# A transformer layer on eight cores: the first steps take their weights by casting loads, and the setup is put in another order

## What was changed

In steps 0 to 2 (gu: 0 to 3) a weight block comes straight from the float32 input by a casting load that GpSimd issues into the ring slot. In the last of these, SyncE stores the slot to DRAM in bf16, and later steps load that copy as before. Only modulation blocks 0 to 3 are loaded at first; the bias tables move behind projection group 11, the gates and the second modulation half into the late part. The sample's gates are computed there too, from the same blocks, and kept in DRAM (gS). GpSimd's stores and loads are issued group by group instead of in one run per step, and the tail loads no w_ada.

```diff
+KEEP = {"Wi": 2, "Wo": 2, "Wd": 2, "gu": 3}
+ADA_BLOCKS = (0, 1, 2, 3, 4, 5, 10, 11, 6, 7, 8, 9)
+FIRST_SLOTS = ((1, 0), (F5, 1), (2, 2), (0, 3), (4, 1), (5, 0), (6, 3), (3, 2))
+FIRST_AFTER = {7: ("Wi", 0, 4), 11: ("Wi", 0, 5), 19: ("Wi", 0, 6), 27: ("Wi", 0, 3), 31: ("ada", 4), 35: ("ada", 5), 39: ("ada", 6), 43: ("ada", 7)}
+ADA_SLOTS = (0, 1, 2, 3, 1, 0, 3, 2, 1, 0, 3, 2)
...
-        for n in range(12):
-            put(("ada", n), n % 4)
-        for key, slot in self.first_weights():
-            put(key, slot)
+        for n in range(4):
+            put(("ada", n), ADA_SLOTS[n])
+        for cb, slot in FIRST_SLOTS:
+            put(("Wi", 0, cb), slot)
+        for n in range(4, 12):
+            put(("ada", n), ADA_SLOTS[n])
...
+    def direct(self, key):
+
+        return key[1] != "S" and key[1] <= KEEP[key[0]]
+
+    def kept(self, key):
+
+        return key[0] != "ada" and key[1] == KEEP[key[0]] and (key[0] != "Wi" or key[2] != 5)
+
+    def slot_free(self, w, key):
+
+        before = self.before[key]
+        if before is not None:
+            w.wait_ge(*self.m.at("w used", before))
+            if self.kept(before):
+                w.wait_ge(*self.m.at("kept", before))
 
...
-        d = [21, self.x_time(i, X_LAST[6]) if more else 0, 23, self.x_time(i, X_LAST[3]) if more else 0, 24, 25]
+        d = [21, self.x_time(i, X_LAST[6]) if more else 0, 23, self.x_time(i, X_LAST[3]) if more else 0, 27, 31]
...
     def tensor_program(self, pe, w):
         self.pe_setup(pe, w)
-        self.pe_gates(pe, w, "P", 8, 128)
         for kind in "FO":
             for p in range(4):
                 self.pe_norm_pair(pe, w, f"{kind}0", p, 4 + p % 2)
         for x in range(X_COUNT):
             self.pe_group(pe, w, 0, x)
+            if x == 11:
+                self.pe_bias_tables(pe, w)
         for k in range(N_SEG):
             self.pe_late(pe, w, -1, k)
+            if k % 3 == 2:
+                self.pe_ada(pe, w, k // 3)
         for i in range(NS):
             self.pe_step(pe, w, i)
-        self.pe_gates(pe, w, "S", 12, 64)
         for p in range(4):
...
-    def pool_w_ada(self, pool, w, n, block):
-        m = self.m
-        before = self.before["ada", n]
-        if before is not None:
-            w.wait_ge(*m.at("w used", before))
-        slot = self.place["ada", n]
-        pool.dma_start(out=self.w_view(slot), in_=self.w_ada[:, block * 512:(block + 1) * 512].rearrange("(k p) c -> p k c", p=128)).then_inc(*m.landed(f"dma_ada{slot}", ("w", ("ada", n))))
+    def pool_w_ada(self, pool, w, n):
+        m, slot, block = self.m, self.place["ada", n], ADA_BLOCKS[n]
+        self.slot_free(w, ("ada", n))
+        pool.dma_start(out=self.w_view(slot), in_=self.w_ada[:, block * 512:(block + 1) * 512].rearrange("(k p) c -> p k c", p=128)).then_inc(*m.landed(f"dma_cast{slot}", ("w", ("ada", n))))
+
+    def pool_weights(self, pool, w, key):
+
+        m = self.m
+        if key[0] == "ada":
+            return self.pool_w_ada(pool, w, key[1])
+        kind, i, b = key
+        slot = self.place[key]
+        self.slot_free(w, key)
+        if kind == "gu":
+            view, cut = self.w_view(slot), slice(b * 256, (b + 1) * 256)
+            pool.dma_start(out=view[:, :, 0:256], in_=self.wg[:, cut].rearrange("(k p) c -> p k c", p=128)).then_inc(*m.landed(f"dma_cast{slot}"))
+            pool.dma_start(out=view[:, :, 256:512], in_=self.wu[:, cut].rearrange("(k p) c -> p k c", p=128)).then_inc(*m.landed(f"dma_cast{slot}", ("w", key)))
+            return
+        if kind == "Wd":
+            half, (k0, k1) = b // 3, WD_BLOCKS[b % 3]
+            src, nk = self.wd[k0 * 128:k1 * 128, half * 512:(half + 1) * 512], k1 - k0
+        else:
+            b = 5 if kind == "Wi" and b == F5 else b
+            src, nk = (self.w_in if kind == "Wi" else self.w_out)[:, b * 512:(b + 1) * 512], 8
+        pool.dma_start(out=self.w_view(slot, nk), in_=src.rearrange("(k p) c -> p k c", p=128)).then_inc(*m.landed(f"dma_cast{slot}", ("w", key)))
 
...
+    def pool_step(self, pool, w, i):
+        m, x = self.m, i + 1
+        more = x < NS
+        for key, slot in self.attention_weights(i, KV):
+            if self.direct(key):
+                self.pool_weights(pool, w, key)
+        if i == 0:
+            self.pool_chunk_store(pool, w, 0)
+            self.pool_own_rows(pool, w, 0)
+        for g in range(self.filled[i]):
+            for key, slot in self.loads_behind(i, g):
+                if self.direct(key):
+                    self.pool_weights(pool, w, key)
+            self.pool_group(pool, w, x, g)
+        loads = [(t, key) for t, key, slot in self.dense_weights(i) if self.direct(key)]
+        if more:
+            for g in range(self.filled[i], self.gap_end(i)):
+                self.pool_due(pool, w, loads, self.x_time(i, g))
+                self.pool_group(pool, w, x, g)
+        for j in range(22):
+            self.pool_due(pool, w, loads, 1 + j)
+            if more:
+                for g in self.ff_groups(i, j):
+                    self.pool_due(pool, w, loads, self.x_time(i, g))
+                    self.pool_group(pool, w, x, g)
+        for k in range(N_SEG):
+            self.pool_late(pool, w, i, k)
+            self.pool_due(pool, w, loads, 23 + k)
+        if more:
+            self.pool_chunk_store(pool, w, x)
+        for s in range(4):
+            w.wait_ge(*m.at("res2", f"O{i}", 1, s))
+            pool.dma_start(out=self.y[i, s * 128:(s + 1) * 128, :], in_=self.xo[:, s, :]).then_inc(*m.landed(f"dma_y{s}", ("y stored", i, s)))
+        if more:
+            self.pool_own_rows(pool, w, x)
 
...
     def gpsimd_program(self, pool, w):
         m = self.m
-        for cb in (1, 5, 0, 2, 4, 6, 3):
-            pool.dma_start(out=self.Wi[cb], in_=self.w_in[:, cb * 512:(cb + 1) * 512].rearrange("(k p) c -> p k c", p=128)).then_inc(*m.landed(f"dma_Wi{cb}", ("Wi", cb)))
+        for n in range(4):
+            self.pool_w_ada(pool, w, n)
         pool.memset(self.qS[:].rearrange("p m h t -> p (m h t)"), 0.0).then_inc(*m.inc("pool_setup", ("qS zero",)))
         w.wait_ge(*m.at("urs"))
-        pool.dma_start(out=self.urd[:], in_=self.et[0:4, 2, 0:384]).then_inc(*m.landed("dma_urd", ("urd",)))
-        for n, block in enumerate((0, 1, 2, 3, 6, 7, 8, 9, 4, 5, 10, 11)):
-            self.pool_w_ada(pool, w, n, block)
-        self.pool_x_rows(pool, w, 0)
-        self.pool_x_stores(pool, w, 0)
-        self.pool_own_rows(pool, w, 0)
-        self.pool_x_rows(pool, w, 1)
-        for c in range(2):
-            pool.dma_start(out=self.Wo[c], in_=self.w_out[:, c * 512:(c + 1) * 512].rearrange("(k p) c -> p k c", p=128)).then_inc(*m.landed(f"dma_Wo{c}", ("Wo", c)))
-        for gb in range(11):
-            cut = slice(gb * 256, (gb + 1) * 256)
-            pool.dma_start(out=self.Wgu[gb][:, :, 0:256], in_=self.wg[:, cut].rearrange("(k p) c -> p k c", p=128)).then_inc(*m.landed(f"dma_Wgu{gb}"))
-            pool.dma_start(out=self.Wgu[gb][:, :, 256:512], in_=self.wu[:, cut].rearrange("(k p) c -> p k c", p=128)).then_inc(*m.landed(f"dma_Wgu{gb}", ("Wgu", gb)))
-        for half in range(2):
-            for bi, (k0, k1) in enumerate(WD_BLOCKS):
-                src = self.wd[k0 * 128:k1 * 128, half * 512:(half + 1) * 512].rearrange("(k p) c -> p k c", p=128)
-                pool.dma_start(out=self.Wd[half][:, k0:k1, :], in_=src).then_inc(*m.landed(f"dma_Wd{half}{bi}", ("Wd", half, bi)))
-        self.pool_chunk_store(pool, w, 0)
+        pool.dma_start(out=self.urd[:], in_=self.urs).then_inc(*m.landed("dma_urd", ("urd",)))
+        for cb, slot in FIRST_SLOTS[0:4]:
+            self.pool_weights(pool, w, ("Wi", 0, cb))
+        for x in range(X_COUNT):
+            if x in FIRST_AFTER:
+                self.pool_weights(pool, w, FIRST_AFTER[x])
+            self.pool_group(pool, w, 0, x)
+        for k in range(N_SEG):
+            self.pool_late(pool, w, -1, k)
+            if k % 3 == 2 and k < 12:
+                self.pool_w_ada(pool, w, 8 + k // 3)
         for i in range(NS):
-            x = i + 1
-            if x < NS:
-                self.pool_x_stores(pool, w, x)
-            if x + 1 < NS:
-                self.pool_x_rows(pool, w, x + 1)
-            if x < NS:
-                self.pool_chunk_store(pool, w, x)
-            for s in range(4):
-                w.wait_ge(*m.at("res2", f"O{i}", 1, s))
-                pool.dma_start(out=self.y[i, s * 128:(s + 1) * 128, :], in_=self.xo[:, s, :]).then_inc(*m.landed(f"dma_y{s}", ("y stored", i, s)))
-            if x < NS:
-                self.pool_own_rows(pool, w, x)
+            self.pool_step(pool, w, i)
...
-        for n, block in enumerate((4, 5, 10, 11)):
-            self.pool_w_ada(pool, w, 12 + n, block)
+        for which, gate in ((0, self.gate1b), (1, self.gate2b)):
+            w.wait_ge(*m.at("res1" if which == 0 else "res2", f"O{NS - 1}", 1, 3))
+            w.wait_ge(*m.at("gS", 2 * which + 1))
```

(166 more changed lines are left out.)

191 lines of the change are left out of this document (91 added, 100 removed).

## The computation

```python
mod = jnp.einsum('bd,de->be', jax.nn.silu(c), w_ada) + b_ada
shift1, scale1, gate1, shift2, scale2, gate2 = jnp.split(mod[:, None, :], 6, axis=-1)
h = rms_norm(x, g_norm1) * (1.0 + scale1) + shift1
z = jnp.einsum('bld,de->ble', h, w_in)              # D 1024 -> 3584: seven blocks of 512
qa, ka, va, qr, kr, vr, gr = jnp.split(z, SPLITS, axis=-1)
...                                                 # differential attention (bias by distance) and retention
x = x + gate1 * jnp.einsum('ble,ed->bld', o, w_out)
h2 = rms_norm(x, g_norm2) * (1.0 + scale2) + shift2
ff = jax.nn.silu(jnp.einsum('bld,df->blf', h2, w_ff_gate)) * jnp.einsum('bld,df->blf', h2, w_ff_up)
x = x + gate2 * jnp.einsum('blf,fd->bld', ff, w_ff_down)     # 2816 -> 1024
```

## The kernel as it stood

| | |
|---|---|
| time, median of 3 | 4053.09 us (4052.34 to 4469.93) |
| profiled execution's own time | 4036.59 us |
| its span, slowest core (of 3999.8 to 4034.1) | 4034.1 us |
| PE busy | 3317.3 us (82%) |
| ACT, DVE, POOL busy | 1931.7, 1323.8, 345.5 us |
| DMA moved | 522.32 MB, mean 129 GB/s |
| hardware queue, software queue | 334.66 MB, 183.80 MB |

### Profiler output for the unedited kernel

The page is one execution under the profiler, slowest core; times in us unless marked ns, Lnnn a source line. Parts: engine busy times, 40 slices in busy tenths (PEclk is TensorE's granted clock), DMA queues, the critical chain, the costliest instruction groups (busy, mean ns, idle before and its releaser), DMA issues.

```text
span 4034.1 us, 60630 instructions; the slowest of 8 cores (3999.8 to 4034.1 us)
## 1 busy us (share of the span) xinstructions
PE 3317.3 (82%) x20862; PEld 1372.1 (34%) x20862; DVE 1323.8 (33%) x2654; ACT 1931.7 (48%) x2979; POOL 345.5 (9%) x548
## 2 busy tenths in 40 slices
PE   0474629888989898998899989999899999998655
PEld 0332214333443343334333443334333342224233
DVE  0043224344344434352434443333333331013121
ACT  0043413265246415752577347772677617982132
POOL 1022101100100010010011001100001000000000
PEclk9586669999999999999999999999999999999866
DMA  9835994632544265234534344424434243213536
GB/s 117 143 102 151 127 127 144 187 127 80 172 149 146 66 189 189 84 101 133 186 115 109 126 140 166 106 89 170 158 101 112 69 164 104 61 55 136 149 100 225
DMA packets 243909, 522.32 MB, mean 129 GB/s; under 512 B 38788, under 2 KB 180299, under 8 KB 214944
## 3 DMA queue, kind: packets, MB, share of 16 engines
q1 hardware_dynamic: 129504, 334.66, 25.3%
q0 software_dynamic: 114112, 183.80, 20.7%
HBM read 514.40 MB, written 86.78 MB: 149 GB/s over the span
## 4 chain that ended last, share of the span: by engine, by line
PE 68%; DMA 9%; ACT 8%; issue 6%; DVE 5%; another core or an unknown queue 3%; POOL 1%; SPq 0%; DVEq 0%; ACTq 0%; POOLq 0%
PE psall L847 12%; PE psall L704 12%; PE psall L830 8%; PE psall L1020 7%; PE psall L1024 7%; PE psall L1041 5%; PE psall L866 4%; PE psall L987 3%; DMA s_ktb<-KT 2%; ACT s_ffT L1471 2%; PE psall L876 2%; PE psall L702 1%; DMA s_browb<-b_ada 1%; DMA s_rt<-rope 1%
## 5 line engine op out<-in xcount | busy, mean ns | idle before, releaser
L1471 ACT ACTIVATE s_ffT<-psall 128x1024 bf16<-128x1024 f32 (+3 forms) x1024 | 980.5, 985 | 371.0 <-PE psall L830 233.3
L847 PE MATMUL psall<-s_ffT,s_vsb 128*128 128x512 bf16 (+2 forms) x2304 | 687.4, 381 | 4.5 <-ACT s_ffT L1471 3.2
L830 PE MATMUL psall<-s_qT,s_ktb 64*128 64x512 bf16 (+2 forms) x2304 | 449.9, 383 | 92.2 <-DMA s_ktb<-KT 38.6
L704 PE MATMUL psall<-s_wring,s_hO 128*128 128x512 bf16 x1536 | 375.8, 386 | 41.2 <-DVE s_et L1734 26.0
L1020 PE MATMUL psall<-s_hN,s_wring 128*128 128x512 bf16 (+1 forms) x1584 | 351.1, 366 | 14.4 <-DMA s_wring<-Wgu 8.0
L1041 PE MATMUL psall<-s_wring,s_ffT 128*128 128x512 bf16 (+1 forms) x1452 | 345.9, 387 | 2.9 <-DMA s_wring<-Wd 2.9
L1024 PE MATMUL psall<-s_hN,s_wring 128*128 128x512 bf16 (+1 forms) x1584 | 345.8, 363 | 2.4 <-DVE s_ffT L2067 1.7
L1495 ACT ACTIVATE s_lg<-psall 128x512 f32<-128x512 f32 (+1 forms) x198 | 110.0, 556 | 460.9 <-PE psall L1020 457.2
L704 PE MATMUL psall<-s_wring,s_hF 128*128 128x512 bf16 x1024 | 271.3, 398 | 26.5 <-DMA s_wring<-Wi 15.6
L2067 DVE TENSOR_TENSOR s_ffT<-psall,s_lg 128x512 bf16<-128x512 f32 (+1 forms) x198 | 126.4, 639 | 474.7 <-PE psall L1024 442.7
L830 PEld LDWEIGHTS psall<-s_qT,s_ktb 64*128 64x128 bf16 x2304 | 116.1, 93 | 475.9 <-issue 474.5
(11 more groups left out here) (256 smaller groups left out, 3401.4 us busy)
## 6 DMA issues: line engine op xcount, KB each, us to landing
s_wring<-Wgu SPq DMA_DIRECT2D x99, 1024.0 KB, 5.9
s_wring<-Wi SPq DMA_DIRECT2D x71, 1024.0 KB, 5.9
s_ktb<-KT SPq DMA_DIRECT2D x288, 128.0 KB, 2.2
s_vsb<-VS SPq DMA_DIRECT2D x288, 128.0 KB, 2.1
s_wring<-Wd SPq DMA_DIRECT2D x36, 1024.0 KB, 6.1
s_rt<-rope POOLq DMA_DIRECT2D x96, 256.0 KB, 3.8
s_wring<-Wo SPq DMA_DIRECT2D x18, 1024.0 KB, 13.3
s_wring<-w_ada POOLq DMA_DIRECT2D x16, 1024.0 KB, 12.6
```

The lines of the kernel that those rows point to most:

```text
L704: mm = pe.matmul(ps[:, b, :], lhsT=hT[:, k, g * 128:(g + 1) * 128], rhs=W[:, k, :], start=k == 0, stop=k == 7)
L830: mm = pe.matmul(self.ps[:, b, c0:512], lhsT=self.ktb[half, n % KV, cut], rhs=self.qT[half, h, c0:512], start=True, stop=True)
L847: mm = pe.matmul(ps[:, 4 + k, c0:512], lhsT=self.vsb[:, n % KV, cut], rhs=self.P[:, g % RING, k, c0:512], start=first, stop=last)
L1471: act.activation(out=self.P[:, g % RING, :, c0:512], in_=ps[:, b0:b0 + 2, c0:512], func=AF.Exp, scale=0.125, bias=bias).then_inc(*m.inc("a ...
```

## Forecast, written ahead of the run

The prediction took the kernel as bound by TensorE from 1000 us on and by waits for weights ahead of that. Sum: 4053 - 235 (front) - 35 (tail) + 120 (dense parts) = 3903 us; predicted 3905, range 3830 to 3985.

## Timing with the edit

Change in run time: -1.6%.

| | before | changed |
|---|---|---|
| undisturbed executions, slowest core | 4052.34 to 4058.64 us | 3985.83 and 3994.45 us |
| ratio, with its 95% interval | 1 | 0.9841 (0.9809 to 0.9873) |
| core 1 in the profiled execution | 4022.9 us | 3982.1 us |
| software queue (casts, stores, rows), core 1 | 183.80 MB, 20.9% of 16 engines | 244.10 MB, 32.0% of 16 engines |
| hardware queue, core 1 | 334.66 MB, 25.3% | 271.21 MB, 20.9% |

The change saves 1.6%, some 64 us of 4053. Core 1 is 40.9 us shorter. That is less than 64 us in part because the profiled execution of before, at 4036.59 us, was shorter than the three in the table.

The account below looks back on a forecast made before the run.

Parts of the forecast that it names:

- the front: Start up to step 0's dense part: casts of Wi and eight modulation blocks go, so it starts near 365 us instead of 602, 235 gained.
- the tail: End of the kernel, 3784.15 to 3823.37 us: its modulation loads and gates, 39 us, go as well; 35 us gained.
- The dense parts: Steps 0 to 3: casts, stores, rows and ropes outlast the matmuls, up to 45 us over eleven gu blocks; 30 each, 120 lost.
- The strongest way to no gain: GpSimd issues casts in order with waiting stores: gu blocks 6 to 7 us later, about 290 us, time 4075; slower given 0.04.

## Afterwards

### Why the prediction was too low

Forecast were 3905 us, 3830 to 3985; the change measured 3986 and 3994, a gain of 1.6% and not of over 2%. The direction was right, the sum was not. The forecast gain was 150 us, and core 1 gained 41. Of the 109 between them 68 lie in what the change adds behind the front, 36 in the front and 6 in the tail.

**The main cause** of the small gain: the cast stream was not removed but repeated. The gu weights alone are cast in four steps, and there the DMA engines are busy for 0.81 to 1.00 of the gated products, against 0.38 to 0.54 before. With gu cast in step 0 only, and its bf16 copy loaded after that, the gated products of steps 1 to 3 fell from 182, 157 and 135 us to 147, 116 and 100 (before: 137, 114, 99), and the kernel took 3900 and 3929 us, where the kernel before took 4037 on the same chip. With no weight cast after step 0 it took 3885, and these products were at 136, 114 and 101.

**The dense parts: 120 us forecast, 174 measured in the gated products and down projections of steps 0 to 3, and 188 in all that was given back.** This is the step that failed. The prediction first bounded the loss of a gated product at 45 us, by the DMA engines' work for each gu block against the matmuls that cover it; 28, 46, 43 and 36 us were measured. Then it cut this to 30 a step "as some loads fall under the attention". Only the first two of the eleven gu loads do: a gu block has two slots, so the other nine can't be issued before the block two earlier is used up, and in step 3 they land 11 to 18 us later where 7 us of matmuls cover them. Three costs were not in the sum. The down projections of steps 0 to 2, whose Wd blocks are cast or stored too, lost 21 us. TensorE is slower as well: behind a wait eight matmuls took up to 3.5 us instead of 1.73, at the lower of the two clocks, 1.2 instead of 2.4 GHz (granted clock 0.88 to 0.91 in these windows, 0.96 to 0.99 before), which makes 6 to 10 us of PE time in each gated product. And in steps 0 to 2 GpSimd issued the gu loads late. As neither the clock nor the late issue was in the bound, it is partly luck that it fitted.

**The strongest way to no gain** was told as GpSimd holding casts back behind stores that wait, 6 to 7 us for each gu block. Something like it was there, behind rope loads rather than stores at the place looked at: in step 1 a gu load was issued 17.2 us after its slot came free, as GpSimd stood for 13.45 us at a rope load ahead of it. On the mean a gu load lost 6.3, 5.3 and 3.2 us in this way in steps 0 to 2, and 0.7 in step 3. Not all of it is on the critical path, for over nine blocks this makes 57 us in step 0, which lost 28. Step 3 lost 36 us with next to none of it, at a DMA share of 1.00, so a loss of this size comes about without GpSimd's order. How the 46 and 43 us of steps 1 and 2 divide between full engines and late issue no run shows: when the gu casts went, GpSimd's order in front of them went too.

**The front, up to step 0's gated product: 235 us forecast, 199 measured.** That the first projection would start 160 us earlier held nearly: 80 us instead of 230, forecast 70. That step 0 would begin at 265 us did not: it was 294.5. From the first projection to step 0 the changed kernel took 214 us and the kernel before 181.5, and 20 of these 33 us are longer waits for rope tables (18.6 us at one place), which GpSimd loads between casting loads. Attention and output projection took 116 us instead of the 100 for which the prediction named no row, with two waits of 7 us for keys; the 198 us of before less its waits of 28.7 and 61.2 are 108. So the times of the kernel before were taken over and the casts of Wi and eight modulation loads put under them at no cost.

The mechanism of the front's gain is in the main the one forecast: the casts no longer stand ahead. The load of Wo waited 28 us for its cast; and the 62 us were a 0.5 MB store of keys, issued behind the casts of all other weights, that took 94.1 us to land while its buffer was wanted. It lands in 31.9 us in the changed kernel, and nothing waits for it. The kernel before with only its twelve modulation loads put ahead of the Wi casts gained nothing clear of noise: ratio 0.9983 (0.9961 to 1.0005). Which part of the 199 us is from casting straight into the ring, which from splitting the modulation and moving the gates, and which from the bias rows and the first rows of x, for which the kernel before waits and the changed one hardly does, wasn't tried.

**The tail: 35 us forecast, 29 measured.** The four modulation loads are gone; a load of sample rows of 10.7 us takes their place as the wait.

**What kind of work it is.** When seven eighths of the gu stores were moved from step 3 to step 0, step 3 fell by 23 us, step 0 rose by 22, and the time stayed at 3994 us. In step 3 the second half of a gu block then landed in 9.8 us instead of 12.9, so stores issued by SyncE lengthen casts issued by GpSimd. The Trainium skill, page "DMA: Bandwidth & Descriptors", section "Issuing engines are not separate DMA queues", says that transfers started by SyncE, ScalarE or GpSimd run on the same 16 DMA engines and interleave there. The trace agrees: together the two queues take 99.4% of the engines' time in step 3 of the changed kernel. With the stores gone, step 3 was still 13 us over the kernel before (8 to 22 over its cores), and what of that is the casts' work and what their landing time stays open.

### What to carry to other kernels

Where a cast stands in the way of a start, casting on the load into SBUF can remove the wait, but each repetition cost the DMA engines here about three times a plain transfer of the same bytes: cast once, store the bf16 copy in that same pass, and read it from then on. Before counting on a load to hide, compare its landing time, with the queues as full as they will be, with the work that the other slots hold, and add the lower clock after each wait. Look also at what stands ahead of the load in its issuer's program. When loads on one queue are put in another order, ask what then comes last, and who waits for that.

### What the runs showed of the hardware

A casting load is dear for the DMA engines. In step 3 of the changed kernel the 21757 packets of GpSimd's queue, most of them gu casts, took 72.4% of 135 us on 16 engines, 72 ns each for 0.54 KB written; with seven eighths of the stores moved to step 0, 21633 took 78.8% of 112 us, 65 ns each. The plain packets beside them in the changed kernel took 27.0% of 135 us for 1811, 322 ns for 7.2 KB. For the bytes written that is a factor of three. A cast reads four bytes for two written, so by an estimate a factor of two of it may lie in the read; no run separates it. The Trainium skill's page "DMA: Bandwidth & Descriptors", section "Why small descriptors are slow (HBM only)", names a fixed cost for each packet. Whether the rest is that, the cast or GpSimd's queue wasn't tried.
